# Five landing slots and a ring of six half chunks, in place of six slots and a ring of four, in a layer that streams its weights

**Profile.** How to read it: one execution, slowest core, us unless ns; L and a number is a source line. 1 busy time by engine, 2 the same in 40 slices (tenths; PEclk the granted TensorE clock), 3 DMA queues, 4 the chain that set the end, 5 groups by cost and what they waited for, 6 DMA issues and landing times.

```text
span 935.6 us, 9800 instructions; the slowest of 8 cores (929.4 to 935.6 us)
## 1 busy us (share of the span) xinstructions
PE 815.5 (87%) x3728; PEld 653.6 (70%) x3728; DVE 755.5 (81%) x828; ACT 507.2 (54%) x627; POOL 16.1 (2%) x34
## 2 busy tenths in 40 slices
PE   3199889999978869875897999999999999999994
PEld 1087679877857669754686687887877777766784
DVE  2677777879697988889699888889977878788787
ACT  1242355245334333332666887777776776666663
POOL 1000000000120000000000000000000000000000
PEclk9999878878889977876688899999999999999998
DMA  8999999999999999999999999999999999999992
GB/s 277 343 335 340 327 344 335 337 340 337 339 327 331 327 335 307 341 342 346 331 338 338 330 343 339 344 337 338 345 338 332 344 344 338 333 341 342 336 331 86
DMA packets 44208, 307.75 MB, mean 329 GB/s; under 512 B 5569, under 2 KB 5713, under 8 KB 7425
## 3 DMA queue, kind: packets, MB, share of 16 engines
q1 hardware_dynamic: 41618, 298.35, 94.0%
q0 software_dynamic: 1904, 8.63, 3.1%
q10 hardware_dynamic: 640, 0.15, 0.1%
HBM read 305.73 MB, written 1.38 MB: 328 GB/s over the span
## 4 chain that ended last, share of the span: by engine, by line
PE 42%; DMA 34%; DVE 14%; ACT 7%; issue 3%; SPq 0%; ACTq 0%; DVEq 0%
DMA raw<-in_wstream 34%; PE banks L1244 10%; PE banks L1239 9%; PE banks L1240 9%; DVE raw L865 6%; DVE low L857 4%; ACT whi L649 4%; PE banks L1183 2%; PE banks L1184 1%; PE banks L1190 1%; PE banks L1159 1%; PE banks L1165 1%; PE banks L1160 1%; ACT xg L686 1%; PE banks L1422 1%
## 5 line engine op out<-in xcount | busy, mean ns | idle before, releaser
L857 DVE TENSOR_TENSOR low<-raw,whi 128x1024 fp32r<-128x1024 f32 x368 | 434.6, 1221 | 115.9 <-ACT whi L649 113.9
L649 ACT ACTIVATE whi<-raw 128x1024 fp32r<-128x1024 f32 x368 | 372.6, 1053 | 232.9 <-DMA raw<-in_wstream 209.2
L865 DVE SCALAR_TENSOR_TENSOR raw<-raw,condb 128x2048 f32<-128x2048 f32 x96 | 218.1, 2285 | 33.1 <-DMA raw<-in_wstream 21.8
L1239 PE MATMUL banks<-whi,h2h 128*128 128x512 f32 x352 | 143.3, 407 | 3.7 <-ACT whi L649 3.7
L1240 PE MATMUL banks<-whi,h2l 128*128 128x512 f32 x352 | 140.5, 399 | 0.0
L1244 PE MATMUL banks<-low,h2h 128*128 128x512 f32 x352 | 113.5, 404 | 0.6
L1159 PE MATMUL banks<-whi,hx 128*128 128x512 f32 x176 | 77.9, 443 | 14.1 <-ACT whi L649 14.1
L1239 PEld LDWEIGHTS banks<-whi,h2h 128*128 128x128 f32 x352 | 67.1, 191 | 22.4 <-ACT whi L649 6.2
L1244 PEld LDWEIGHTS banks<-low,h2h 128*128 128x128 f32 x352 | 65.8, 191 | 21.6 <-DVE low L857 6.8
L1240 PEld LDWEIGHTS banks<-whi,h2l 128*128 128x128 f32 x352 | 67.1, 191 | 14.7
L1160 PE MATMUL banks<-whi,hx 128*128 128x512 f32 x176 | 76.7, 436 | 0.0
(11 more groups left out here) (212 smaller groups left out, 1058.3 us busy)
## 6 DMA issues: line engine op xcount, KB each, us to landing
raw<-in_wstream SPq DMA_DIRECT2D x282, 1024.0 KB, 13.1
xg<-in_xkeys POOLq DMA_DIRECT2D x4, 1024.0 KB, 12.5
raw<-in_wstream SPq DMA_DIRECT2D x3, 512.0 KB, 11.2
rpbr<-in_rpb POOLq DMA_DIRECT2D x8, 136.0 KB, 8.4
xs<-in_xown POOLq DMA_DIRECT2D x1, 1024.0 KB, 11.5
out_y<-xs SPq DMA_DIRECT2D x4, 256.0 KB, 2.9
V<-in_vc POOLq DMA_DIRECT2D x1, 512.0 KB, 16.0
KTt<-in_kcT POOLq DMA_DIRECT2D x1, 512.0 KB, 10.9
```

Source lines behind the costliest of these rows:

```text
L649: A(whi[:, m % HALVES, :], raw[:, SLOT[n], x * 1024:(x + 1) * 1024], ACT.Copy).then_inc(hi_ready, 1)
L857: W.tensor_tensor(low_half(n, x), raw[:, SLOT[n], x * 1024:(x + 1) * 1024], whi[:, m % HALVES, :].bitcast(f32), ALU.subtract).then_inc(lo_ ...
L865: W.scalar_tensor_tensor(out=w, in0=w, scalar=1.0, in1=condb[:, :], op0=ALU.mult, op1=ALU.mult, accum_out=msum[:, 8 * g + i:8 * g + i + 1] ...
L1239: mm(out, xh[:, kb + kk, :], hi[:, w], start=first and kk == 0, stop=False)
```

**Old kernel.**

| | us |
|---|---|
| median of 3 runs | 938.32 (937.99 to 939.48) |
| the profiled execution | 937.37 |
| its span, slowest core (core 4) | 935.6 |
| spans of the 8 cores | 929.4 to 935.6 |
| TensorE busy | 815.5 (87%) |
| VectorE busy | 755.5 (81%) |
| ScalarE busy | 507.2 (54%) |
| DMA | 307.75 MB, mean 329 GB/s |

**Computes.**

```python
mod = silu(cond) @ w_mod + b_mod              # 2048 x 12288: shift, scale, gate, twice
h   = x * (1 + scale1) + shift1
z   = h @ w_in                                # q, k, v of 8 heads of neighbourhood attention,
                                              # and low-rank q, kv of 8 latent-attention heads
o   = concat(neighbourhood_attention(z), latent_attention(z)) @ w_o
x   = layernorm(alpha * x + gate1 * o)
gate, up = split((x * (1 + scale2) + shift2) @ w_gu)      # 2048 x 11264
x   = layernorm(alpha * x + gate2 * ((silu(gate) * up) @ w_down))   # 5632 x 2048
```

**Patch.**

`SLOTS` goes from 6 to 5, which takes one place of 8 KB per partition from `raw` (and with it from `low`). `HALVES` goes from 4 to 6, which adds two places of 4 KB per partition to `whi`. The memory in use is the same. At most five loads can be outstanding or in use in place of six; ScalarE may be six halves (three chunks) ahead of TensorE in place of four. The table that assigns chunks to slots is worked out anew for five slots. Nothing else changes.

```diff
-SLOTS = 6
+SLOTS = 5
 LATE_MODS = 4
 ROW_PITCH = 2048 + 128
-HALVES = 4
+HALVES = 6
 NGROUPS = 12
```

**Estimate beforehand.** The prediction took the weight stream to bound the kernel where the change acts. It summed 938.3 us + 3 (projections) + 1 (around the attention) to about 942.3 us, with a range of 937 to 951 us.

**Effect.** Change in run time: +1.8%.

The kernel with five slots and a ring of six takes 955.53 us (954.93 to 956.62) against 938.9 us (937.99 to 940.32) before: ratio 1.0179, 95% interval 1.0166 to 1.0191. It is slower by 16.6 us, four times what was forecast, and outside the range. In the profiled execution (954.93 us) the slowest core, core 0, has a span of 953.0 us. The mean of the eight spans went from 931.8 to 945.5 us.

What follows compares the result with a forecast made beforehand.

Steps and rivals of the forecast that it cites:

- the direction and what bounds it: Whole kernel: slower, bound by the weight stream, time without queued loads not made up; chance 0.58 for slower by over 0.2%.
- no loss in the feed-forward part: Feed-forward part: five slots turn in 15.3 us, leaving 9.9 us for landing, above the shortest 7.2 us; next to no loss.
- the ring: Longer buffer of high parts: can only remove ScalarE's waits on TensorE, 21.4 us in 52 short pieces; counted as nothing.
- the size of both losses: Loads coming too late were put at 3 us in the projections and 1 us around the attention.
- the mean use off the mean turn: Projections: with about 9.1 us of use, five slots leave 7.5 us for landing, hardly above the shortest, 7.1 us.
- the longest wait of a load: Projections: the issuing queue had waited up to 10.8 us for a projection matmul at L1165, so some loads come late.
- the way to the other side: Load queue never runs dry with five outstanding: 938.3 us, or 936; chances 0.32 for within 0.2%, 0.10 for faster.

**Why the prediction was wrong.**

**The main cause.** The stream of weights sets the time, and with five slots it runs short of issued loads in the projections and around the attention, because VectorE releases the modulation chunks too late for the slots that are left. There one or two slots are taken for long (by the four kept chunks, which the attention uses late, for 19 to 42 us each, by kv chunks of the projections for 16 us), the stream of modulation chunks turns in the three or four that remain, and each of these stays 2.3 us for its sum plus up to 6 us in line behind splits and attention work on VectorE. The line was as long with six slots (a modulation chunk held its slot for 3.8 us in the median from 50 to 250 us, 3.6 with five), but there it was covered. With five, the time with at most two loads outstanding grew from 41 to 139 us per core between 50 and 850 us, and the DMA share fell from 0.99 to 0.95 and 0.93 in the two stages (core 4 before, core 0 after). VectorE's part is shown by taking half of the sum away: with half of each modulation sum left out, the kernel with five slots took 938.8 us (1.0026 of the kernel before, 1.0009 to 1.0043) in place of 955.5 us (1.0179). With a third of TensorE's passes left out in the projections, five slots still took 13.7 us more than six. What the long-held chunks add was not tested by taking them away. The time is that of the slowest core: its span grew by 17.4 us, the mean of the eight by 13.6 us, and the rest is cores that ended further apart.

**Right: the direction and what bounds it.** The prediction said that the weight stream bounds the kernel and that time without queued loads is not made up. It is not: the feed-forward part ran at 339 GB/s before and after, and returned nothing.

**Right: no loss in the feed-forward part.** It took a use of 5.4 us off a turn of five slots and expected landings of 9.9 us; they were 10.4, at full rate.

**Right: the ring is worth nothing.** It counted nothing for the ring, since ScalarE's waits for TensorE were short and in a stage that waits for the stream. Five slots with the old ring of four took 954.3 us, ratio 1.0178 (1.0114 to 1.0243), like the change; an effect of a few us either way would not show in that interval.

**Wrong: the size of both losses.** It put 3 us on the projections and 1 us on the attention, both without a sum. Five slots in the projections alone cost 8.1 us (ratio 1.0086, 1.0058 to 1.0114), around the attention alone 4.9 us (1.0052, 1.0028 to 1.0075). Two steps made it too small:

- It took the mean use off the mean turn and set the rest, 7.5 us, against the shortest landing seen, 7.1 us, as if the stream only suffered below that. The shortest landing is no bound at which loss begins: with five slots one of 5.6 us occurs, of a load issued at 248.2 us with a single other one outstanding. Four slots in the feed-forward part, where all uses are about 5 us, leave 7.1 us by the same sum and cost 8.2 us over 380 us, 2.2%. The projections with 7.5 us left lost 8.1 us over 265 us, 3.1%. So a remainder of this size costs even where uses are alike; that the uneven uses of the projections (2.3 to 16 us) make it dearer fits, and was not tested apart.
- It looked for the late release on TensorE, by the longest wait of a load (10.8 us, for a projection matmul), and gave the attention 1 us without a look at who releases there. The queue's largest releaser outside the feed-forward part was another, VectorE's modulation sum, and one of its waits was nearly as long. In the kernel before (core 4, whole span; us in total, times, longest):
```profile
SPq L546 <- DVE raw L865: 291.7, 91, 10.3
```
In the attention, from 300 to 400 us after the change, the queue's waits were these:
```profile
SPq L546 <- DVE raw L865: 89.6, 25, 7.3
SPq L546 <- PE banks L1290: 2.9, 1, 2.9
```
All its waits there but one were for VectorE's modulation sum. In the projections, from 50 to 250 us, 65 waits on the eight cores ended with a single load outstanding; 53 of them were for the modulation sum and 12 for TensorE. Before the change no wait there ended with fewer than two.

**Wrong: the way to the other side.** The prediction's strongest rival was that short landings keep the DMA share at 0.99, so that nothing is lost. The share that had held at 0.98 to 1.00 with six slots was 0.93 to 0.98 on the eight cores with five from 50 to 250 us.

Why a chunk waits in line: in the trace after, on core 0, a modulation chunk landed at 314.6 us; VectorE waited until 316.13 us for the high parts of a weight chunk that stands ahead in its program, split that chunk, and began the sum at 318.40 us. So a chunk that only needs 2.3 us held its slot for 6.1 us; the longest such hold on the eight cores was 8.3 us. The Trainium skill, page "PSUM — Partial Sum Buffer", section "Engine vs sequencer instructions", calls the queues of ScalarE, VectorE and GpSimd strict FIFO; the trace agrees.

**What to carry to other kernels.**

In a kernel that a stream bounds, size the landing slots by the stage with the most uneven uses: count the slots that long-held chunks take there, and ask whether the rest cover a load's landing plus the whole line of the engine that releases them. That is a rule drawn from this case and not tried on another. A mean of use against a mean of turn told which stage would lose here, but not how much; counting from the trace the time with two, one and no load outstanding, and whom the next load waits for at those moments, gives size and culprit. Memory moved from landing slots to a buffer further along the path, where no wait of weight was, buys nothing.

**What the runs showed of the hardware.**

A stream of 1 MB loads moved 337 GB/s with three loads outstanding (mean of the eight cores, 50 to 850 us, with six and with five slots), and no more than 338 with four. Below three the count alone does not tell the rate. With two outstanding from 50 to 250 us it was 336 GB/s with six slots, 298 with five, and 329 with five and half sums; with four slots in the feed-forward part, where two were outstanding most of the time, the eight cores moved 327 to 335. With one outstanding it was 255 with five slots, and 337 in the 2.8 us per core that were left of this state with half sums.

Neighbouring cores ended apart. With five slots the cores 0 and 1, 2 and 3, 4 and 5, 6 and 7 ended at 953.0 and 941.5, 941.4 and 950.6, 935.7 and 949.8, 951.1 and 940.7 us: in each pair one is 9 to 14 us later in this execution, and which one changes from run to run; with six slots the two of a pair were at most 3 us apart in the profiled execution, and 3 us in the median, 9 at most, in 12 others on another chip. The span of the slowest core thus grew by 17.4 us while the mean grew by 13.6. With five slots in the projections alone, cores 4 and 5 moved 350 and 323 GB/s from 250 to 300 us, together 673; before, 335 and 333. The Trainium skill, page "HBM Reference", section "Specifications (TRN2)", says that the two cores of a memory domain share its bandwidth, about 358 GB/s each when both stream. A core that takes what its neighbour leaves would fit both, but no run here set it apart from other causes. The 339 to 340 GB/s that all eight cores moved from 530 to 850 us before the change, at a DMA share of 1.00, are the measured figure here and lie 5% below 358.
